# Sums of down-projection weight blocks by an adding transfer instead of VectorE

## What was changed

For a down product whose weight quadrants are summed with a plus sign (products 1, 7 and 6 of seven, in both chunks of both layers), the second block no longer goes to f_b. GpSimd waits until the first block has landed in its slot, then issues a transfer of the second block onto the same slot that adds to what is there (accum_op=add). ScalarE waits for that transfer instead of VectorE's sum. Differences, and all sums of up weights, stay on VectorE. Five semaphores are added to each MLP, and 18 semaphores of earlier phases are kept in a list that is cleared and released during the second layer's attention.

```diff
     def w_summed(u):
-        return product(u // 4).w[1] is not None
+        return product(u // 4).w[1] is not None and not w_grown(u)
+
+    def w_grown(u):
+        pr = product(u // 4)
+        return not pr.up and pr.w[2] > 0
...
+    w_added = [sem(f"w_added{i}") for i in range(W_SLOTS)]
...
+    def w_complete(u):
+
+        if w_grown(u):
+            return w_added[u % W_SLOTS], 16 * sum(w_grown(v) for v in range(u % W_SLOTS, u + 1, W_SLOTS))
+        return w_arrived(u)
...
-                    if pr.w[1] is not None:
+                    if w_summed(u):
                         load_second(("w", u), w_block(cfg, pr.up, pr.chunk, pr.w[1], u % 4))
...
                 if w_summed(u):
                     act.wait_ge(*summed.done(("w", u)))
                 else:
-                    act.wait_ge(*w_arrived(u))
+                    act.wait_ge(*w_complete(u))
...
+            for u in range(UNITS):
+                pr = product(u // 4)
+                if w_grown(u):
+                    pool.wait_ge(*w_arrived(u))
+                    pool.dma_start(w_raw[u % W_SLOTS][:, :], w_block(cfg, pr.up, pr.chunk, pr.w[1], u % 4), accum_op=ALU.add)\
+                        .then_inc(w_added[u % W_SLOTS], 16)
...
+        early_sems, early_list = ExitStack(), []
+
+        def early_sem(nm):
+            early_list.append(early_sems.enter_context(nc.semaphore(nm)))
+            return early_list[-1]
...
+        env["spent"].given.extend(early_list)
+        env["spent"].stack.enter_context(early_sems)
         windowed()
```

More of the change, by code:

```diff
@@ L3588, in program @@
         for g in range(NG):
-            w_sems[f"g{g}"] = [sem(f"w_g{g}_{c}") for c in range(3)]
-        w_sems["m"] = [sem(f"w_m{c}") for c in range(len(m_ranges))]
+            w_sems[f"g{g}"] = [early_sem(f"w_g{g}_{c}") for c in range(3)]
+        w_sems["m"] = [early_sem(f"w_m{c}") for c in range(len(m_ranges))]
         mlstm(nc, env, dict(
@@ L3633, in dilated @@
                         kv_rows=kv_rows, spread=spread, store_sample=store_sample, copy_sample=copy_sample)
-        wo_sem0 = sem("wo_loaded0")
+        wo_sem0 = early_sem("wo_loaded0")
         def prefetch_wo0(sp):
@@ L3709, in program @@
         keys = key_stack.enter_context(nc.sbuf_tensor("sample_keys", [P, 9, WB], F32))
-        x_loaded = [sem(f"x_loaded{i}") for i in range(3)]
+        x_loaded = [early_sem(f"x_loaded{i}") for i in range(3)]
         def load_acc(sp, n):
```

## The computation

```python
D_MODEL, D_FF, DEPTH = 1024, 4096, 2
def sq_relu_mlp(x, w_up, w_down):
    return jnp.square(jax.nn.relu(x @ w_up)) @ w_down
...
xp = layer_norm(ALPHA * xp + sq_relu_mlp(xp, w_up[layer], w_down[layer]), ln2_g[layer], ln2_b[layer])
```

## The kernel as it stood

| | before |
|---|---|
| median of 3 runs | 2936.18 us (2928.71 to 2936.94) |
| profiled execution | 2933.86 us, span 2932.1 us |
| TensorE busy | 2734.4 us (93%) |
| VectorE busy | 1958.9 us (67%) |
| ScalarE busy | 1212.5 us (41%) |
| GpSimd busy | 41.8 us (1%) |

### Its profile

How to read it: one execution, slowest core, us unless ns; L and a number is a source line. 1 busy time by engine, 2 the same in 40 slices (tenths; PEclk the granted TensorE clock), 3 DMA queues, 4 the chain that set the end, 5 groups by cost and what they waited for, 6 DMA issues and landing times. The chain is left out here.

```text
span 2932.1 us, 40404 instructions
## 1 busy us (share of the span) xinstructions
PE 2734.4 (93%) x15671; PEld 2283.9 (78%) x15671; DVE 1958.9 (67%) x3297; ACT 1212.5 (41%) x2073; POOL 41.8 (1%) x52
## 2 busy tenths in 40 slices
PE   8998899999996979999999995999889999999996
PEld 7997788887884757888888884788777888888884
DVE  5556445445335766788859888676756778858788
ACT  4323234234223335453355435454535453354534
POOL 0000000000000110000000000000000000000000
PEclk9998899999997989999999997999999999999998
DMA  4004412435888964553557434121324553557433
GB/s 160 32 25 116 155 60 100 184 139 188 307 270 299 368 242 184 194 215 119 186 183 263 167 125 168 61 98 47 118 72 180 194 204 117 188 184 258 172 115 133
DMA packets 153420, 483.13 MB, mean 165 GB/s; under 512 B 21336, under 2 KB 36888, under 8 KB 149592
## 3 DMA queue, kind: packets, MB, share of 16 engines
q1 hardware_dynamic: 153240, 480.67, 46.9%
HBM read 434.19 MB, written 102.25 MB: 183 GB/s over the span
## 5 line engine op out<-in xcount | busy, mean ns | idle before, releaser
L3123 ACT CAST f_W_hi<-f_W_raw 128x1024 fp32r<-128x1024 f32 x224 | 235.2, 1052 | 470.9 <-DVE f_W_raw L3309 447.1
L3019 PE MATMUL f_ps<-f_R_hi,f_W_hi 128*128 128x512 f32 x896 | 353.5, 395 | 9.2 <-DVE f_R_lo L3343 9.2
L3019 PE MATMUL f_ps<-f_R_lo,f_W_hi 128*128 128x512 f32 x896 | 352.4, 393 | 0.0
L3019 PE MATMUL f_ps<-f_R_hi,f_W_lo 128*128 128x512 f32 x896 | 352.1, 393 | 0.0
L3048 PE MATMUL f_ps<-f_W_hi,f_R_hi 128*128 128x512 f32 x896 | 350.7, 391 | 1.1 <-DVE f_R_lo L3343 1.1
L3048 PE MATMUL f_ps<-f_W_lo,f_R_hi 128*128 128x512 f32 x896 | 350.6, 391 | 0.0
L3048 PE MATMUL f_ps<-f_W_hi,f_R_lo 128*128 128x512 f32 x896 | 349.5, 390 | 0.0
L3298 DVE TENSOR_TENSOR f_W_lo<-f_W_raw,f_W_hi 128x1024 fp32r<-128x1024 f32 x224 | 273.1, 1221 | 33.7 <-ACT f_W_hi L3123 33.7
L3355 DVE TENSOR_TENSOR f_h<-f_h,f_ps 128x1024 f32<-128x1024 f32 x128 | 153.3, 1218 | 155.7 <-PE f_ps L3001 107.3
L3019 PEld LDWEIGHTS f_ps<-f_R_hi,f_W_hi 128*128 128x128 f32 x896 | 169.5, 189 | 44.0 <-issue 9.6
L3048 PEld LDWEIGHTS f_ps<-f_W_hi,f_R_hi 128*128 128x128 f32 x896 | 168.1, 188 | 41.9 <-issue 1.9
(11 more groups left out here) (512 smaller groups left out, 5671.5 us busy)
## 6 DMA issues: line engine op xcount, KB each, us to landing
f_W_raw<-in_w_up SPq DMA_DIRECT2D x112, 512.0 KB, 3.6
f_W_raw<-in_w_down SPq DMA_DIRECT2D x112, 512.0 KB, 3.5
f_b<-in_w_up SPq DMA_DIRECT2D x80, 512.0 KB, 4.7
f_b<-in_w_down SPq DMA_DIRECT2D x80, 512.0 KB, 4.5
f_R_raw<-xT_f SPq DMA_DIRECT2D x40, 512.0 KB, 5.8
w_group<-in_w_in_ab SPq DMA_DIRECT2D x9, 2048.0 KB, 10.9
f_b<-xT_f SPq DMA_DIRECT2D x32, 512.0 KB, 6.0
out<-in_cache_dil_kv SPq DMA_DIRECT2D x8, 2016.0 KB
```

The costliest lines, as they stand in the source:

```text
L3019: last = pe.matmul(out[:, f * 512:(f + 1) * 512], wp[:, ws], xp[:, xs], start=(k == 0 and i == 0), stop=(k == 3 and i == 2))
L3123: nc.scalar.copy(w_hi[u % W_SLOTS][:, :], w_raw[u % W_SLOTS][:, :]).then_inc(w_high, 1)
```

## Measured

New time over old: 1.0027, so close to no change.

| | before | after |
|---|---|---|
| median of 20 runs | 2931.34 us (2928.71 to 2936.94) | 2940.14 us (2932.04 to 2945.23) |
| ratio, 95% interval | | 1.0027 (1.0021 to 1.0033) |
| profiled execution, span | 2932.1 us | 2938.3 us |

What follows compares the result with a forecast made beforehand. TensorE was taken to set the pace in the down products, so VectorE's freed 58.5 us counted nothing; -2 to +5 us over two layers and about 1 us for semaphores went with a forecast of 2938 us, range 2922 to 2966.

Steps and rivals of the forecast that it cites:

- -2 to +5 us: Last down products, both layers together: each layer gains at most VectorE's 1.2 us or loses up to 2.6 us.
- no measurable change: Whole kernel: 2938 us, the same time as before, chance 0.60, against faster 0.12 and slower 0.28.
- Taking 58.5 us of sums off VectorE: Down products 1, 7 and 6: 48 of 160 sums at 1219 ns leave VectorE; worth nothing in steady products.
- the four units between issue and use: Steady down products: four units of about 5.5 us hide a sum ready 7 to 13 us after first issue.
- the assumed 3.5 to 9: Adding transfer's landing time in us: one to two times a plain transfer's 3.5 to 4.5 us.
- The last product is the tight place: Last down product: 10.4 us from last weight's issue to rounding, TensorE at double pace, sum ready after 7 to 13.
- About 1 us for clearing 18 more semaphores: Between the layers: 18 more semaphores to clear may cost about 1 us.
- An adding transfer of 20 us: Strongest slower case: 6.3 us a unit against 5.5, some 13 us late per last product, about 3000 us; slower overall 0.28.

## Review

### Why the prediction was right, and where it was mis-sized

- **The main cause.** The kernel became 0.27% slower (8 to 9 us of 2931) because in the last down product of each layer the adding transfers come too late. TensorE's waits there grew from 0.9 to 2.7 us in layer 0 and from 0.3 to 3.1 us in layer 1. With adding transfers in that product alone, 8 of 48, the kernel took 1.0037 (1.0025 to 1.0049) of the time before: the whole loss. With that product's sums back on VectorE and the other 40 left it took 1.0009 (1.0000 to 1.0018).
- **The forecast of 2938 us is near the measured 2940.14 in part by luck.** It lies 2 us above 2936.18 us, the median of the three runs before that were known then; twenty runs gave 2931.34. What the change itself adds was put at -2 to +5 us and about 1 for semaphores, with "no measurable change" as the likeliest outcome (0.60). It added 8 to 9 us, which is measurable.
- **Taking 58.5 us of sums off VectorE is worth nothing in the steady products: right.** VectorE's busy time fell from 1958.9 to 1903.1 us, and in a stretch of 140 us inside a down stage TensorE issued 618 matmuls before and after. TensorE did not wait for VectorE there, so a freed VectorE only waits longer.
- **In the steady products the delay is hidden by the four units between issue and use: right.** The adding transfer landed in 6.7 us (median), inside the assumed 3.5 to 9, and in the steady stretch from 1290 to 1440 us TensorE's only wait is 0.2 us.
- **The last product is the tight place: right in place, wrong in size.** The sum was to be ready 7 to 13 us after the first issue, for -2 to +5 us over both layers. In layer 1 ScalarE began to round it 16.2, 14.2 and 14.2 us after that issue for the last three units (before: 10.0, 9.1 and 10.4), and the second down stages (from a layer's last up matmul to its last down matmul) grew by 3.7 and 4.6 us, 8.3 together. The term that was too small is the time of the transfers in that place, priced by their medians over the whole run. There the adding transfers share the transfer engines with the layer norm's two broadcast loads and the last plain weight loads: two adding transfers took 9.7 and 10.2 us, and the last plain load 8.8 instead of 3.6.
- **The collision was missed.** The layer norm's loads stood in the trace of before, between the last two weight loads. With them issued only after the last sum, the last three adding transfers of layer 1 took 5.3 to 5.9 us and the second down stages were 0.0 and 1.1 us longer than before; by time this kernel took 1.0014 (1.0005 to 1.0023). In the kernel before, the same later issue gave no gain (1.0007, 0.9998 to 1.0016). So the collision is most of the loss by the trace; by time its share is less sharp, about half (0.13 of 0.27%), and I leave it between the two. The rest is put down to the serial order of load and addition, which no run took out by itself.
- **A stall's second price was not in the sum.** After a wait of 2.63 us in layer 1 the granted clock was at its lower level, 1.2 GHz, for a part of the time (mean 0.81 over 5 us, where it had been 1.00), and seven matmul steps took 0.43 us each instead of 0.23: 1.4 us more. Layer 0 paid about 1.5 us in the same way, so this is some 3 of the 8.3 us. It does not follow every such wait: with adding transfers in the last product alone, a wait of 2.69 us in layer 0 left the clock at 1.00.
- **About 1 us for clearing 18 more semaphores: not seen, and not excluded.** No row gave that figure. From the last matmul of layer 0 to the last input transposes of layer 1 it was 412.1 us before and 411.6 after, but the same stretch varies between 410.5 and 415.9 us in the profiled executions, so 1 us could not be seen.
- **An adding transfer of 20 us would make it about 3000 us: did not happen**; the longest of the 48 took 10.2 us.

The Trainium skill, "DMA: Bandwidth & Descriptors", section "Issuing engines are not separate DMA queues", says that transfers issued by SyncE and by GpSimd run on the same 16 engines and interleave. This case's traces agree: issued by another engine, the adding transfers still lengthen SyncE's loads and are lengthened by them. With the layer norm's loads moved behind the last sum, the last plain load of layer 1 ran beside two adding transfers and took 6.3 us instead of 3.6; with those loads in place, two adding transfers took 9.7 and 10.2 us instead of 5.5 and 5.9.

### What to carry to other kernels

Work taken off an engine that the bottleneck does not wait for buys nothing, however much it is; what counts is whether its replacement has the same latency where the pipeline is shallowest. Look there first: here the delay that the steady products hid came out, for the most part, in the last product of each layer, which is taken in another order. And price a transfer by what else is in flight at that moment, not by its median over the run.

### What was not expected of the hardware

- The adding transfer is dear in engine time: the packets of its 25.17 MB took 5.0% of the 16 engines' span, while taking the same bytes off the plain queue freed 2.2 points. In the steady down products the engines' share rose from 0.42 to 0.53 at slightly fewer GB/s (145 to 141).
- GpSimd took 0.86 us (median of 48, at most 1.01) to issue a 512 KB adding transfer; SyncE's plain load shows 0.33 us.
- Behind TensorE's wait of 2.63 us in layer 1 the granted clock stood at its lower level (1.2 GHz), and the matmuls ran at nearly half pace for about 3 us; behind one of 2.69 us in another run it stayed at 1.00.
